# Output projections of a two-layer hybrid encoder: plain 32-bit products in place of three products of rounded halves, with seven weight loads moved to the attention's end

## Chip, cores and metric

The kernel runs on one core of one Trainium2 chip. The metric is the device time of one execution in microseconds (us); the median of several runs is compared. The profile is one execution, taken by the hardware profiler.

## The reference, cut to what matters

Two layers work on 576 tokens (512 of a prompt, 64 of a running stream) of width 1024. Each layer is a token mixer (attention), an output projection, a layer norm, a router and a mixture of 32 experts, and a second layer norm:

```python
for layer in range(DEPTH):                                   # DEPTH = 2
    # layer 0: forgetting and stick-breaking heads; layer 1: latent attention
    y = o.reshape(B, S, HEADS * HEAD_DIM) @ w_out            # (576 x 1024) @ (1024 x 1024)
    x = layer_norm(ALPHA * x + y, ln_g[layer, 0], ln_b[layer, 0])
    # top-1 group, then top-2 experts inside it, weights comb
    hid = silu(x @ w_gate[e]) * (x @ w_up[e]) * comb[e]      # 32 experts, hidden width 256
    moe = sum_e(hid @ w_down[e])
    x = layer_norm(ALPHA * x + moe, ln_g[layer, 1], ln_b[layer, 1])
```

All tensors are float32. The change is in `o @ w_out`, once in each layer, and in when the experts' weights are loaded.

## The kernel before

**The program.** Each layer is a row of blocks; all engines meet between two blocks. The attention leaves its result turned round, features on the partitions, in `mix` (seen as `mixT`, 8 tiles `j` of 128 features by 640 token columns). Then `mixer_out_and_mixture` runs one block that holds the output projection, the norm, the router (class `MixOut`) and the mixture (`mixture`). A third block, `combine`, adds the experts' results.

**The output projection.** The tokens are five tiles `t` of 128 rows (the last 64). For each tile, `out_proj(t, ...)` (L1164) makes two PSUM banks of 512 columns, `h` = 0 and 1, each summed over the 8 feature tiles `j`: 16 products a tile, 80 a layer. A product takes a 128 x 128 piece of `mixT` as the stationary operand and a 128 x 512 piece of `w_out` as the moving one. `split_matmul` (L196) makes it from three products of rounded 32-bit halves (type `float32r`): high by high, high by low, low by high. The halves come from `split_hi` on ScalarE (L189) and `split_lo` on VectorE (L193): `mixT` is split a tile at a time into `mix_hi` and `mix_lo`, `w_out` in 16 pieces into `w_hi` and `w_lo`. The first products wait, piece by piece, for `w_lo_done`.

**Behind each tile.** VectorE adds the residual and norms the tile (`add_norm`, after `y_ready`), TensorE turns it round (`turn_x`, L1185) and makes the router's logits (`logits`, L1197); ScalarE stores the tile to `x_d` in DRAM. TensorE's order is written out by hand: the products of tile `t` stand ahead of `turn_x(t - 1)`, and `logits(t - 2)` stands behind the first four products of tile `t`. After the fifth tile come the last logits, the choice of experts and the lists of tokens; then GpSimd gathers, for each block of the mixture, 64 rows of `x_d` by an indirect DMA (L1683).

**The mixture.** Blocks of 64 tokens, one expert each, 32 in a layer here. A block needs its expert's gate and up weights (`w_gu`, 2048 KB) and down weights (`w_dn`, 1024 KB). Both come through a ring of `DEEP` = 6 places each, 18 MB in all. SyncE issues the loads in a fixed order, all on its one queue: block `b` is loaded into place `b % 6` once block `b - 6` has released it (`gu_used`, `dn_used`).

**Who lends what to whom.** Places 0 and 1 of `w_gu` hold `w_out` during the projection. Before the change, places 2 to 5 and four `w_dn` places share their memory with `w_hi`, `w_lo`, `mix_hi`, `mix_lo` and with `small`, the norm's gains and the router's weights. So the ring's first loads wait (`sync` of `MixOut`):

```python
sp.wait_ge(self.w_lo_done, 2 * J)            # w_out has been split: places 0 and 1 are free
prefetch_gate_up(k, sp, layer, [0, 1])
sp.wait_ge(self.y_ready, NT)                 # the last product of the fifth tile
...                                          # w_dn 0 to 3 and w_gu 2 to 4: seven loads
sp.wait_ge(self.logit_done, NT)              # the last logits
prefetch_gate_up(k, sp, layer, [5])
prefetch_down(k, sp, layer, [4, 5])
```

Of the kernel before, what the change touches and what calls it, by code (L numbers as in the profile page):

```python
# [19 lines left out]
P = 128  # L20
# [5 lines left out]
NT = 5  # L26
# [1044 lines left out]
class MixOut:  # L1071
# [7 lines left out]
    def __init__(self, k, c, tag, layer, r):  # L1079
        self.k, self.nc, self.layer, self.r = k, k.nc, layer, r  # L1080
        sb = lambda n, s, d=F32: c.enter_context(k.nc.sbuf_tensor(f"{tag}_{n}", s, d))
        sem = lambda n: new_signal(k, f"{tag}_{n}")
        self.n_p = 64 + (32 if layer == 0 else 0)

        room = k.mix_rooms
        self.w = [k.w_gu[h][0] for h in range(2)]
        self.w_hi, self.w_lo, self.mix_hi, self.mix_lo = room["w_hi"], room["w_lo"], room["mix_hi"], room["mix_lo"]
        small = room["small"][:, :, :].rearrange("p j n -> p (j n)")
        self.g, self.b = small[:, 0:D], small[:, D:2 * D]
        at = 2 * D  # L1090
        self.wr = small[:, at:at + J * (GROUPS + NE)].rearrange("p (j n) -> p j n", j=J)
        at += J * (GROUPS + NE)
        self.br = small[:, at:at + GROUPS + NE]
        self.stats, self.mv = sb("stats", [P, 2, 2, 6]), sb("mv", [P, 2, 4])


        self.neg_g, self.gate, self.gap, self.e_gap, self.den = (sb(n, [P, NT]) for n in "neg_g gate gap e_gap den".split())
        self.e_of, self.turn_f, self.rank, self.place = (sb(n, [P, 2, NT]) for n in "e_of turn_f rank place".split())
        self.flag, self.held = sb("flag", [P, 2, NT]), sb("held", [P, 2, NT])
        self.count = sb("count", [P, NE])  # L1100
        self.lst, self.far, self.tok = (sb(n, [CB, NE]) for n in "lst far tok".split())

        self.p_in, self.mixT_act, self.mixT_dve, self.y_ready, self.y_read, self.steps_s, self.var_done, self.inv_done, self.x_ready = (
            sem(n) for n in "p_in mixT_act mixT_dve y_ready y_read step var_done inv_done x_ready".split())
        self.xt_ready, self.xt_copied, self.logit_mm, self.logit_done, self.out_sem = (
            sem(n) for n in "xt_ready xt_copied logit_mm logit_done out".split())
        self.pad, self.blank, self.w_hi_done, self.w_lo_done = (sem(n) for n in "pad blank w_hi_done w_lo_done".split())
        self.gmax_done, self.gap_done, self.gexp_done, self.egap_done, self.hot_done, self.ranked, self.listed, self.lists_done, self.tokens_ready = (
            sem(n) for n in "gmax_done gap_done gexp_done egap_done hot_done ranked listed lists_done tokens_ready".split())

        self.mixT = k.mix[:, :, :].rearrange("p t d -> p (t d)").rearrange("p (j q) -> p j q", j=J)
        self.xtr = banks(k, 2, 2)
        self.y = lambda t: banks(k, 4 + 2 * (t % 2), 2)
        self.lg = banks(k, 0, 1)
        self.cum = banks(k, 1, 1)[:, 0:(NT + 1) * NE]
        self.lists = banks(k, 0, 1)[0:CB, 256:256 + NE]
# [21 lines left out]
    def sync(self, sp):  # L1138
# [6 lines left out]
        sp.dma_start(self.wr, k.w_r[layer]).then_inc(self.p_in, 16)  # L1145
        sp.dma_start(self.br, k.b_r[layer:layer + 1, :].to_broadcast([P, GROUPS + NE])).then_inc(self.p_in, 16)

        sp.wait_ge(self.w_lo_done, 2 * J)
        prefetch_gate_up(k, sp, layer, [0, 1])

        sp.wait_ge(self.y_ready, NT)
        for n in range(3):
            prefetch_down(k, sp, layer, [n])
            prefetch_gate_up(k, sp, layer, [n + 2])
        prefetch_down(k, sp, layer, [3])

        sp.wait_ge(self.logit_done, NT)
        prefetch_gate_up(k, sp, layer, [5])
# [2 lines left out]
    def tensor(self, pe):  # L1161
        k, nc = self.k, self.nc

        def out_proj(t, first, last):  # L1164
            if first == 0:
                pe.wait_ge(self.mixT_act, t + 1)
                pe.wait_ge(self.mixT_dve, t + 1)
                if t >= 2:
                    pe.wait_ge(self.y_read, t - 1)
            for n in range(first, last):  # L1170
                h, j = n // J, n % J
                if t == 0:
                    pe.wait_ge(self.w_lo_done, n + 1)
                part = lambda a: a[:, t % 2, j, 0:ROWS[t]]
                done = split_matmul(nc, self.y(t)[0:ROWS[t], h * BANK:(h + 1) * BANK], (part(self.mix_hi), part(self.mix_lo)),
                                    (self.w_hi[h][:, j, :], self.w_lo[h][:, j, :]), j == 0, j == J - 1)
            if last == 2 * J:
                done.then_inc(self.y_ready, 1)

# [60 lines left out]
    def scalar(self, act):  # L1240
# [5 lines left out]
                                 self.xtr[:, 0:width * P].rearrange("p (j q) -> p j q", q=P)[:, :, 0:ROWS[t]],  # L1246
                                 ACT.Copy).then_inc(self.xt_copied, 1)

        def copy_mix(t):
            if t >= 2:  # L1250
                act.wait_ge(self.y_ready, t - 1)
            split_hi(nc, self.mix_hi[:, t % 2, :, 0:ROWS[t]], self.mixT[:, :, t * P:t * P + ROWS[t]]).then_inc(self.mixT_act, 1)

        def store(t):
            act.wait_ge(self.x_ready, t + 1)
            act.dma_start(k.x_d[t * P:t * P + ROWS[t], :], k.x[0:ROWS[t], t, :]).then_inc(self.out_sem, 16)

        copy_mix(0)
        copy_mix(1)
        for h in range(2):  # L1260
            act.wait_ge(k.w_out_in[self.layer][h], 16)
            for j in range(J):
                split_hi(nc, self.w_hi[h][:, j, :], self.w[h][:, j, :]).then_inc(self.w_hi_done, 1)
        for t in range(NT):
            if t + 2 < NT:
                copy_mix(t + 2)
            if t >= 1:
                store(t - 1)
                copy(t - 1, J)
# [11 lines left out]
    def vector(self, dve):  # L1281
        k, nc, v = self.k, self.nc, self.nc.vector
        steps = self.steps = Steps(dve, self.steps_s)
        e_of, rank, place, turn_f, flag, held = self.e_of, self.rank, self.place, self.turn_f, self.flag, self.held

        def copy_mix(t):
            dve.wait_ge(self.mixT_act, t + 1)
            if t >= 2:
                dve.wait_ge(self.y_ready, t - 1)
            split_lo(nc, self.mix_lo[:, t % 2, :, 0:ROWS[t]], self.mixT[:, :, t * P:t * P + ROWS[t]],  # L1290
                     self.mix_hi[:, t % 2, :, 0:ROWS[t]]).then_inc(self.mixT_dve, 1)

        def add_norm(t):
            dve.wait_ge(self.y_ready, t + 1)
# [73 lines left out]
                    last = v.tensor_scalar(self.hot_s[:, c_, t, :], k.iota[:, 0:NE], e_of[:, c_, t:t + 1], held[:, c_, t:t + 1], ALU.is_equal, ALU.mult)  # L1368
            last.then_inc(self.listed, 1)

        copy_mix(0)
        copy_mix(1)
        for h in range(2):
            for j in range(J):
                dve.wait_ge(self.w_hi_done, h * J + j + 1)
                split_lo(nc, self.w_lo[h][:, j, :], self.w[h][:, j, :], self.w_hi[h][:, j, :]).then_inc(self.w_lo_done, 1)
        dve.wait_ge(self.p_in, self.n_p)
        for t in range(NT):
            if t + 2 < NT:
                copy_mix(t + 2)  # L1380
            if t >= 2:
                add_bias(t - 2)
            if t == NT - 1:
# [787 lines left out]

def mixer_out_and_mixture(k, layer, r):

    with ExitStack() as c:
        sb = lambda n, s: c.enter_context(k.nc.sbuf_tensor(f"mix{layer}_{n}", s, F32))
        w_hi, w_lo = [sb(f"w_hi{h}", [P, J, BANK]) for h in range(2)], [sb("w_lo0", [P, J, BANK])]
        k.mix_rooms = {"w_hi": w_hi, "w_lo": w_lo, "small": sb("small", [P, J - 2, 2 * EH])}
        w_lo.append(sb("w_lo1", [P, J, BANK]))  # L2180
        k.mix_rooms["mix_hi"], k.mix_rooms["mix_lo"] = sb("mix_hi", [P, 2, J, P]), sb("mix_lo", [P, 2, J, P])
    with ExitStack() as c:

        room = k.xT[:, :, :].rearrange("p j n -> p (j n)")
# [112 lines left out]
```

## Time and profile before

| | us |
|---|---|
| median of 3 runs | 1491.33 (1490.42 to 1494.95) |
| the profiled execution's own time | 1488.06 |
| its span, first to last instruction | 1486.2 |
| TensorE busy | 1200.4 (81% of the span) |
| VectorE / ScalarE / GpSimd busy | 675.6 / 434.9 / 238.0 |
| layer 0: output projection, first product to the last | 370.90 to 435.40 |
| layer 0: mixture's first block begins | 471.80 |

The span is cut into stages with different limits, so the shares of the whole say little; what a stage is worth is read from its own stretch. Times in the trace are counted from the span's start. A "busy" TensorE is not TensorE at its peak: a matrix instruction's time holds its way through the array, and the next one starts before it ends, so a pace is read from start to start. One 32-bit product that is not split shows as two matrix instructions of the same shape.

### The profile page before, as it was taken

How to read it: one execution, taken by the hardware profiler on the slowest of the kernel's cores; microseconds unless marked ns; L12 is line 12 of the kernel's file. 1: busy time of each engine (PE TensorE's matmuls, PEld its weight loads, DVE VectorE, ACT ScalarE, POOL GpSimd, SP SyncE). 2: the span in 40 equal slices, each digit the busy share in tenths (PEclk: the TensorE clock that was granted, in tenths of full speed). 3: DMA queues.
4: the chain of work that ended last, by engine and by line, in shares of the span. 5: the costliest groups of instructions: out<-in, count | busy, mean ns of one | idle time of the engine just before them, and what ended most of it. 6: DMA issues, size and time to landing. Idle time of an engine off the chain costs nothing. (4 is left out here: it accounts for less than half of the span.)

```text
span 1486.2 us, 24147 instructions
## 1 busy us (share of the span) xinstructions
PE 1200.4 (81%) x8148; PEld 829.6 (56%) x8148; DVE 675.6 (45%) x1855; ACT 434.9 (29%) x985; POOL 238.0 (16%) x370
## 2 busy tenths in 40 slices
PE   6887888996994998778479699999799499777750
PEld 4766677774873554434245567676587355444420
DVE  4455664444563442222164355556656345222217
ACT  3455664335200211101022144444621021101102
POOL 1111112222012222111100000000001223112116
PEclk9999999998995999999779899999999599999985
DMA  4222123422539999999560210000033999999945
GB/s 164 75 62 72 30 95 103 160 61 77 213 142 368 376 360 380 379 373 398 189 221 1 92 70 15 29 16 15 29 133 135 366 374 355 358 378 388 394 191 189
DMA packets 61382, 290.80 MB, mean 196 GB/s; under 512 B 12689, under 2 KB 23121, under 8 KB 44257
## 3 DMA queue, kind: packets, MB, share of 16 engines
q1 hardware_dynamic: 49408, 265.90, 48.5%
q0 software_dynamic: 10560, 18.90, 4.0%
q10 hardware_dynamic: 1312, 4.72, 0.8%
q8 instruction: 56, 0.92, 0.3%
q14 instruction: 46, 0.37, 0.1%
HBM read 275.91 MB, written 29.29 MB: 205 GB/s over the span
## 5 line engine op out<-in xcount | busy, mean ns | idle before, releaser
L1745 PE MATMUL psum<-w_gu,moe_xgT 128*64 128x256 f32 x1968 | 259.8, 408 | 71.9 <-DMA w_gu<-in_w_gate_up 54.4
L1745 PEld LDWEIGHTS psum<-w_gu,moe_xgT 128*64 128x64 f32 x1968 | 153.8, 145 | 162.3 <-issue 115.2
L199 PE MATMUL psum<-x_hi,ab_w_hi 128*128 128x288 f32 x384 | 125.5, 327 | 7.4 <-ACT ab_k_tok L723 4.7
L1792 ACT ACTIVATE moe_silu<-psum 64x256 f32<-64x256 f32 x64 | 24.2, 378 | 338.8 <-PE psum L1745 294.1
L1816 DVE COPY moe_xgT<-psum 128x512 f32<-128x512 f32 x64 | 44.3, 692 | 164.1 <-PE psum L1735 163.2
L201 PE MATMUL psum<-x_hi,ab_w_lo 128*128 128x288 f32 x384 | 115.4, 301 | 0.0
L200 PE MATMUL psum<-x_lo,ab_w_hi 128*128 128x288 f32 x384 | 115.4, 300 | 0.0
L1694 POOL DMA_INDIRECT y_d<-mix,moe_slots x60 | 55.5, 925 | 363.5 <-DVE mix L1829 357.5
L1762 PE MATMUL psum<-w_dn,moe_hidT 128*64 128x512 f32 x352 | 85.1, 604 | 2.2 <-issue 2.2
L1824 DVE COPY moe_hidT<-psum 128x128 f32<-128x128 f32 x64 | 18.7, 292 | 144.3 <-PE psum L1753 142.8
L199 PEld LDWEIGHTS psum<-x_hi,ab_w_hi 128*128 128x128 f32 x384 | 74.3, 193 | 13.5 <-issue 11.8
L1797 ACT ACTIVATE mix<-psum 64x512 f32<-64x512 f32 x64 | 37.7, 589 | 134.8 <-PE psum L1762 134.8
L200 PEld LDWEIGHTS psum<-x_lo,ab_w_hi 128*128 128x128 f32 x384 | 74.1, 193 | 3.8 <-issue 2.4
L201 PEld LDWEIGHTS psum<-x_hi,ab_w_lo 128*128 128x128 f32 x384 | 73.7, 192 | 0.0
L199 PE MATMUL psum<-mix_w_hi,mix_mix_hi 128*128 128x512 f32 (+1 forms) x160 | 65.0, 406 | 9.7 <-DVE mix_w_lo L193 9.7
L1829 DVE COPY mix<-psum 64x512 f32<-64x512 f32 x64 | 44.4, 694 | 52.4 <-PE psum L1762 52.4
L632 PE MATMUL psum<-ab_kT,ab_q 128*128 128x128 f32 (+4 forms) x160 | 64.5, 510 | 4.2 <-DVE cum_tok L361 2.5
L780 ACT ACTIVATE mla_probs<-mla_score,mla_small 128x128 f32<-128x128 f32 (+4 forms) x80 | 48.3, 603 | 58.0 <-DVE mla_small L901 57.0
L201 PE MATMUL psum<-mix_w_hi,mix_mix_lo 128*128 128x512 f32 (+1 forms) x160 | 63.5, 397 | 0.0
L200 PE MATMUL psum<-mix_w_lo,mix_mix_hi 128*128 128x512 f32 (+1 forms) x160 | 63.5, 397 | 0.0
L1683 POOL DMA_INDIRECT mix<-x_d,moe_tokens x54 | 51.0, 945 | 61.0 <-issue 58.7
L632 PE MATMUL psum<-mla_kh,mla_q 96*128 96x128 f32 (+4 forms) x160 | 59.7, 479 | 0.9 <-DVE mla_q L872 0.9
(307 smaller groups left out, 2182.3 us busy)
## 6 DMA issues: line engine op xcount, KB each, us to landing
w_gu<-in_w_gate_up SPq DMA_DIRECT2D x54, 2048.0 KB, 34.9
w_dn<-in_w_down SPq DMA_DIRECT2D x44, 1024.0 KB, 36.8
xT<-in_w_down SPq DMA_DIRECT2D x20, 1024.0 KB, 40.1
w_gu<-in_w_gate_up SPq DMA_DIRECT2D x10, 1536.0 KB, 40.6
w_gu<-in_w_out SPq DMA_DIRECT2D x4, 2048.0 KB, 8.5
combine_ys<-y_d SPq DMA_DIRECT2D x16, 512.0 KB, 8.2
xT<-in_w_gate_up SPq DMA_DIRECT2D x10, 512.0 KB, 42.8
xT<-cum_d SPq DMA_DIRECT2D x8, 544.0 KB, 6.8
```

The lines of the kernel that those rows point to most:

```text
L199: nc.tensor.matmul(dst, r32(ah), r32(bh), start=first, stop=False)
L200: nc.tensor.matmul(dst, r32(ah), r32(bl), start=False, stop=False)
L201: return nc.tensor.matmul(dst, r32(al), r32(bh), start=False, stop=last)
L632: last = nc.tensor.matmul(slot(u)[0:rows, 0:min(width, BANK)], q, key[:, 0:min(width, BANK)], start=True, stop=True)
L780: nc.scalar.activation(at_unit(probs, u)[0:rows], at_unit(score, u)[0:rows], ACT.Exp, scale=-1.0, bias=small[0:rows, u % NT, 0:1], accum_o ...
L1683: pool.indirect_dma_start(out=xg[n], out_offset=None, in_=k.x_d[:, :], in_offset=bass.IndirectOffsetOnAxis(ap=idx, axis=0), bounds_check=T ...
L1694: pool.indirect_dma_start(out=k.y_d[:, :], out_offset=bass.IndirectOffsetOnAxis(ap=idx, axis=0), in_=yo[n], in_offset=None, bounds_check=2 ...
L1745: last = nc.tensor.matmul(gu(s)[h * CB:(h + 1) * CB, 0:EH], xgT[:, s, j, :], gate_up_tile(k.w_gu[n], j)[:, h * EH:(h + 1) * EH], start=(j ...
L1762: last = nc.tensor.matmul(y(s)[h * CB:(h + 1) * CB, :], hidT[:, s, j, :], w_dn[n][:, j, h * BANK:(h + 1) * BANK], start=(j == 0), stop=(j ...
L1797: nc.scalar.activation(yo[n][:, 0:BANK], y(s)[0:CB, :], ACT.Copy).then_inc(y_act, 1)
L1816: nc.vector.tensor_copy(xgT[:, s, :, :].rearrange("p j q -> p (j q)"), xtr(s)).then_inc(xgT_ready, 1)
L1829: nc.vector.tensor_copy(yo[n][:, BANK:D], y(s)[CB:P, :]).then_inc(y_dve, 1)
```

## The change

Each product of the output projections becomes one plain 32-bit product of `mixT` and `w_out` as they lie. The splits of both, their buffers and their semaphores go. `small` moves into the sixth `w_gu` place. Three `w_gu` places (2 to 4) and four `w_dn` places (0 to 3) are therefore free from the attention's end, and their seven loads are issued at the start of the block, behind the small loads. Places 0 and 1 hold `w_out` until the last product, so their loads wait for `y_ready` of the fifth tile. The last three places are loaded as before.

```diff
@@ MixOut.sync (SyncE)
         sp.dma_start(self.br, k.b_r[layer:layer + 1, :].to_broadcast([P, GROUPS + NE])).then_inc(self.p_in, 16)
 
-        sp.wait_ge(self.w_lo_done, 2 * J)
+        for n in range(3):
+            prefetch_gate_up(k, sp, layer, [n + 2])
+            prefetch_down(k, sp, layer, [n])
+        prefetch_down(k, sp, layer, [3])
+
+        sp.wait_ge(self.y_ready, NT)
         prefetch_gate_up(k, sp, layer, [0, 1])
-
-        sp.wait_ge(self.y_ready, NT)
-        for n in range(3):
-            prefetch_down(k, sp, layer, [n])
-            prefetch_gate_up(k, sp, layer, [n + 2])
-        prefetch_down(k, sp, layer, [3])
 
         sp.wait_ge(self.logit_done, NT)
         prefetch_gate_up(k, sp, layer, [5])
@@ MixOut.tensor (TensorE)
         def out_proj(t, first, last):
-            if first == 0:
-                pe.wait_ge(self.mixT_act, t + 1)
-                pe.wait_ge(self.mixT_dve, t + 1)
-                if t >= 2:
-                    pe.wait_ge(self.y_read, t - 1)
+            if first == 0 and t >= 2:
+                pe.wait_ge(self.y_read, t - 1)
             for n in range(first, last):
                 h, j = n // J, n % J
-                if t == 0:
-                    pe.wait_ge(self.w_lo_done, n + 1)
-                part = lambda a: a[:, t % 2, j, 0:ROWS[t]]
-                done = split_matmul(nc, self.y(t)[0:ROWS[t], h * BANK:(h + 1) * BANK], (part(self.mix_hi), part(self.mix_lo)),
-                                    (self.w_hi[h][:, j, :], self.w_lo[h][:, j, :]), j == 0, j == J - 1)
+                if t == 0 and j == 0:
+                    pe.wait_ge(k.w_out_in[self.layer][h], 16)
+                done = nc.tensor.matmul(self.y(t)[0:ROWS[t], h * BANK:(h + 1) * BANK], self.mixT[:, j, t * P:t * P + ROWS[t]],
+                                        self.w[h][:, j, :], start=(j == 0), stop=(j == J - 1))
@@ MixOut.scalar (ScalarE)
-        copy_mix(0)
-        copy_mix(1)
-        for h in range(2):
-            act.wait_ge(k.w_out_in[self.layer][h], 16)
-            for j in range(J):
-                split_hi(nc, self.w_hi[h][:, j, :], self.w[h][:, j, :]).then_inc(self.w_hi_done, 1)
         for t in range(NT):
-            if t + 2 < NT:
-                copy_mix(t + 2)
             if t >= 1:
                 store(t - 1)
                 copy(t - 1, J)
@@ MixOut.vector (VectorE)
-        copy_mix(0)
-        copy_mix(1)
-        for h in range(2):
-            for j in range(J):
-                dve.wait_ge(self.w_hi_done, h * J + j + 1)
-                split_lo(nc, self.w_lo[h][:, j, :], self.w[h][:, j, :], self.w_hi[h][:, j, :]).then_inc(self.w_lo_done, 1)
         dve.wait_ge(self.p_in, self.n_p)
         for t in range(NT):
-            if t + 2 < NT:
-                copy_mix(t + 2)
             if t >= 2:
                 add_bias(t - 2)
```

On TensorE, where layer 0's attention ends (L657, L472) and the projection begins, these rows stood before; names `mix_w_hi`, `mix_mix_hi` and so on are the halves:

```order
L657 MATMUL psum<-ab_probsT,ab_v_all 64x64 x10
L472 UNCONDITIONAL_BRANCH
L1726 UNCONDITIONAL_BRANCH
L199 MATMUL psum<-mix_w_hi,mix_mix_hi 128x512
L200 MATMUL psum<-mix_w_lo,mix_mix_hi 128x512
L201 MATMUL psum<-mix_w_hi,mix_mix_lo 128x512
```

At the same place there stand now, on to the second tile's turn (L1179) and the first logits (L1191):

```order
L657 MATMUL psum<-ab_probsT,ab_v_all 64x64 x10
L472 UNCONDITIONAL_BRANCH
L1692 UNCONDITIONAL_BRANCH
L1169 MATMUL psum<-w_gu,mix 128x512 x32
L1179 MATMUL psum<-ident,x 128x128 x8
L1169 MATMUL psum<-w_gu,mix 128x512 x4
L1191 MATMUL psum<-w_gu_0,xT 128x36 x8
```

Each trio has become one product that reads `mix` and `w_out` (in `w_gu`) themselves; the order of the tiles, turns and logits is the same.

On SyncE's queue, from the last small load of the block to the ring's last place, these loads stood before (`w_gu_0` are `w_gu` places 2 to 5; the last places lie in `xT`):

```order
L1146 DMA mix_small<-in_b_r 128x36
L1038 DMA w_gu<-in_w_gate_up 128x4096 x2
L1050 DMA w_dn<-in_w_down 128x2048
L1038 DMA w_gu_0<-in_w_gate_up 128x4096
L1050 DMA w_dn<-in_w_down 128x2048
L1038 DMA w_gu_0<-in_w_gate_up 128x4096
L1050 DMA w_dn<-in_w_down 128x2048
L1038 DMA w_gu_0<-in_w_gate_up 128x4096
L1050 DMA w_dn<-in_w_down 128x2048
L1038 DMA w_gu_0<-in_w_gate_up 128x3072
L1038 DMA xT<-in_w_gate_up 128x1024
L1050 DMA xT<-in_w_down 128x2048 x2
```

And now:

```order
L1145 DMA w_gu_0<-in_b_r 128x36
L1038 DMA w_gu_0<-in_w_gate_up 128x4096
L1050 DMA w_dn<-in_w_down 128x2048
L1038 DMA w_gu_0<-in_w_gate_up 128x4096
L1050 DMA w_dn<-in_w_down 128x2048
L1038 DMA w_gu_0<-in_w_gate_up 128x4096
L1050 DMA w_dn<-in_w_down 128x2048 x2
L1038 DMA w_gu<-in_w_gate_up 128x4096 x2
L1038 DMA w_gu_0<-in_w_gate_up 128x3072
L1038 DMA xT<-in_w_gate_up 128x1024
L1050 DMA xT<-in_w_down 128x2048 x2
```

The two loads of places 0 and 1 have moved from ahead of the seven others to behind them; the waits that stand between these rows are those of the diff.

## Rows read from the trace of the kernel before

**Rows 1.** The page: DMA busy tenths in 40 slices of the span.

```profile
DMA  4222123422539999999560210000033999999945
```

**Rows 2.** Stretches of both layers: engines' busy time, granted clock, DMA share, GB/s.

```profile
core 0: us, PE busy (x) PEld busy (x) DVE busy (x) ACT busy (x) POOL busy (x), PEclk, DMA share, GB/s
366.70:370.90 4.20, 0.00 (x0) 0.03 (x1) 3.11 (x4) 4.20 (x7) 1.18 (x3) 0.58 0.95 396
370.90:435.40 64.50, 64.50 (x314) 51.78 (x315) 39.10 (x100) 11.87 (x18) 6.10 (x4) 0.97 0.40 151
435.40:461.77 26.37, 14.36 (x86) 13.26 (x84) 18.85 (x102) 4.30 (x14) 1.52 (x1) 0.57 0.97 398
461.77:471.80 10.03, 1.08 (x8) 0.96 (x9) 0.69 (x1) 0.00 (x0) 6.95 (x8) 0.50 1.02 350
...
481.20:709.00 227.80, 195.89 (x1463) 107.36 (x1462) 74.06 (x195) 33.44 (x64) 50.29 (x54) 0.97 1.01 379
1073.31:1077.51 4.20, 0.00 (x0) 0.03 (x1) 3.11 (x4) 4.20 (x7) 1.17 (x3) 0.58 0.68 242
1077.51:1141.98 64.47, 64.47 (x314) 51.72 (x315) 39.09 (x100) 11.87 (x18) 6.10 (x4) 0.97 0.26 102
```

**Rows 3.** Who waited for whom, 481 to 709: total us, times, longest.

```profile
PE psum L1745 <- DMA w_gu<-in_w_gate_up: 27.3, 12, 4.4
```

**Rows 4.** Timeline where layer 0's projection begins: start, us, engine, line.

```profile
365.23 0.80 PE L657 MATMUL psum<-ab_probsT,ab_v_all 128*64 128x64 f32 x20 [0.55 <-issue]
...
366.70 2.00 ACT L189 ACTIVATE mix_mix_hi<-mix 128x1024 fp32r<-128x1024 f32 x2 [2.42 <-PEq L472]
...
368.61 8.42 ACT L189 ACTIVATE mix_w_hi<-w_gu 128x512 fp32r<-128x512 f32 x16
...
370.90 0.77 PE L199 MATMUL psum<-mix_w_hi,mix_mix_hi 128*128 128x512 f32 x1 [4.87 <-DVE mix_w_lo L193]
...
376.65 0.39 PE L199 MATMUL psum<-mix_w_hi,mix_mix_hi 128*128 128x512 f32 x1
...
379.82 0.81 SPq L1038 DMA_DIRECT2D w_gu<-in_w_gate_up  x2
...
382.77 0.39 PE L199 MATMUL psum<-mix_w_hi,mix_mix_hi 128*128 128x512 f32 x1
```

**Rows 5.** Two matrix instructions of `combine`'s plain products, 13 starts apart.

```profile
782.16 0.59 PE L2136 MATMUL psum<-mix,xT 128*128 128x512 f32 x1
...
787.74 0.59 PE L2136 MATMUL psum<-mix,xT 128*128 128x512 f32 x1
```

**Rows 6.** Stretch in which the granted clock was low, columns as in Rows 2.

```profile
367.39:374.21 6.82, 3.31 (x8) 2.69 (x9) 6.42 (x9) 6.82 (x13) 0.49 (x2) 0.50 0.97 397
```

**Rows 7.** SyncE's timeline after the projection: the ring's loads.

```profile
435.40 0.33 SPq L1050 DMA_DIRECT2D w_dn<-in_w_down  x1
...
450.18 0.33 SPq L1038 DMA_DIRECT2D w_gu<-in_w_gate_up  x1
...
451.03 0.91 SPq L1050 DMA_DIRECT2D xT<-in_w_down  x2
```

**Rows 8.** GpSimd's timeline: the first gather.

```profile
461.77 1.20 POOL L1683 DMA_INDIRECT mix<-x_d,moe_tokens  x1 [21.75 <-issue]
```

**Rows 9.** TensorE's timeline where the mixture begins.

```profile
469.79 1.08 PE L1735 MATMUL psum<-ident,mix 64*128 64x64 f32 x8 [9.96 <-DMA mix<-x_d,moe_tokens]
471.80 6.03 PE L1745 MATMUL psum<-w_gu,moe_xgT 128*64 128x256 f32 x32 [0.93 <-issue]
```

**Rows 10.** DMA issues of three short stretches (from 461.7, 725, 451.6): us to landing.

```profile
mix<-x_d,moe_tokens POOLq DMA_INDIRECT x6, 9.7
...
y_d<-mix,moe_y_idx POOLq DMA_INDIRECT x2, 2.9
...
xT<-in_w_down SPq DMA_DIRECT2D x1, 1024.0 KB, 29.7
```

**Rows 11.** SyncE's timeline: the first place that a block releases.

```profile
477.86 0.33 SPq L1038 DMA_DIRECT2D w_gu<-in_w_gate_up  x1
```

More of the change, by code:

```diff
@@ L1083, in __init__ @@
         self.n_p = 64 + (32 if layer == 0 else 0)
-        room = k.mix_rooms
         self.w = [k.w_gu[h][0] for h in range(2)]
-        self.w_hi, self.w_lo, self.mix_hi, self.mix_lo = room["w_hi"], room["w_lo"], room["mix_hi"], room["mix_lo"]
-        small = room["small"][:, :, :].rearrange("p j n -> p (j n)")
+        small = k.w_gu[5][0].rearrange("p j n -> p (j n)")
         self.g, self.b = small[:, 0:D], small[:, D:2 * D]
@@ L1101, in __init__ @@
         self.lst, self.far, self.tok = (sb(n, [CB, NE]) for n in "lst far tok".split())
-        self.p_in, self.mixT_act, self.mixT_dve, self.y_ready, self.y_read, self.steps_s, self.var_done, self.inv_done, self.x_ready = (
-            sem(n) for n in "p_in mixT_act mixT_dve y_ready y_read step var_done inv_done x_ready".split())
+        self.p_in, self.y_ready, self.y_read, self.steps_s, self.var_done, self.inv_done, self.x_ready = (
+            sem(n) for n in "p_in y_ready y_read step var_done inv_done x_ready".split())
         self.xt_ready, self.xt_copied, self.logit_mm, self.logit_done, self.out_sem = (
             sem(n) for n in "xt_ready xt_copied logit_mm logit_done out".split())
-        self.pad, self.blank, self.w_hi_done, self.w_lo_done = (sem(n) for n in "pad blank w_hi_done w_lo_done".split())
+        self.pad, self.blank = sem("pad"), sem("blank")
         self.gmax_done, self.gap_done, self.gexp_done, self.egap_done, self.hot_done, self.ranked, self.listed, self.lists_done, self.tokens_ready = (
@@ L1247, in copy @@
                                  ACT.Copy).then_inc(self.xt_copied, 1)
[L1249 to L1252, printed above, removed]
         def store(t):
@@ L1284, in vector @@
         e_of, rank, place, turn_f, flag, held = self.e_of, self.rank, self.place, self.turn_f, self.flag, self.held
[L1286 to L1291, printed above, removed]
         def add_norm(t):
@@ L2176, in mixer_out_and_mixture @@
     with ExitStack() as c:
[L2177 to L2182, printed above, removed]
         room = k.xT[:, :, :].rearrange("p j n -> p (j n)")
```

## The prediction

> **What bounds the kernel now.** The page comes first: its DMA slices are full in two long runs, the two mixtures, and nearly idle elsewhere [rows 1]. The stretches cut one layer into stages [rows 2]. In the mixture (481.20 to 709.00) the DMA share is 1.01 at 379 GB/s while TensorE waits for weights: 27.3 us in 12 waits [rows 3]. So that stage is paced by the stream of weights. In the projection (370.90 to 435.40) TensorE is busy 64.50 of 64.50 us, VectorE 39.10 and ScalarE 11.87: TensorE's pace sets the end. Layer 1 repeats it to within 0.1 us (64.47) [rows 2]. Between the two stand a router of 26.37 us that ends with the first gather, and 10.03 us until the first block [rows 2]; of these, 8.0 us are the gather itself (461.77 to 469.79) [rows 8, 9].
>
> So two questions decide: when does the last product end, and when does the stream of weights start to run without a stop? The stream can't run on before the first block has released a place, since the ring holds 18 MB and no more. In this trace that is at 477.86 [rows 11]. But the ring's last load was issued at 451.5, as the second of a pair, and landed 29.7 us later, at 481.2 [rows 7, 10]. The stream was then 3.3 us behind its ring.
>
> **The change part by part, for one layer.**
>
> The products. A plain product is two matrix instructions. In `combine` the same shape (128 x 128 by 128 x 512, nothing split) starts 13 times in 787.74 - 782.16 = 5.58 us, 0.429 each, so 0.858 a product [rows 5]. A trio of halves costs (382.77 - 376.65) / 9 = 0.680 [rows 4]. 80 products: 68.6 for 54.4, **+14.3 us**. Nothing hides it, as TensorE is the busy engine. The turns and logits between them stay.
>
> The page "FP8 and Floating Point Precision" of the Trainium skill (TensorE Precision Notes) says that a true 32-bit product takes 4 passes through the array. The row of `combine` gives 0.858 / 0.227 (a third of a trio) = 3.8. By four passes of the halves' pace the term would be 80 x (0.907 - 0.680) = +18.1. I go by the row, which has the very shape.
>
> The head. ScalarE begins at 366.70, when the block opens; the first product starts at 370.90, held by the splits [rows 4]. Now it needs only `mixT` and the first half of `w_out`. I let it start at 366.9, 0.2 after the block: **-4.0 us**, between -4.2 and -3.7. Layer 1 has the same 4.20 us [rows 2]. The second half of `w_out` is wanted 8 products later, at 373.8; ScalarE's 16 pieces ran through from 368.61 without a stop, so it read that half from 372.8 [rows 4], and the wait is free. All removed work of ScalarE and VectorE costs nothing more: both were far from full.
>
> The clock. TensorE's last work of the attention ends at 366.0 [rows 4]; from 367.39 to 374.21 the granted clock is 0.50, the 1.2 GHz level, and 8 products take 3.31 us in it [rows 6], for 1.8 at the later pace. Now the engine stands idle 0.9 us rather than 4.9. I take it that the clock stays up: **-1.5 us**. If it falls for a stretch of work as long as before, nothing is won and a little lost; if it is low for the whole 6.8 us, the net is +1.9.
>
> The ring's loads. Seven (10.5 MB, three of 2048 KB and four of 1024) start behind the block's small loads. At 398 GB/s [rows 2] they take 26.3 us of a projection of 70 and more: done long before. The small loads and layer 0's `x` stand ahead of them on the queue; should they still be late, the first tile's sum waits, and its turn stands behind the second tile's 13.7 us of products. Places 0 and 1 lose their early load (379.82 [rows 4]) and go out behind the fifth tile: 4.2 MB, 10.5 us, wanted some 30 us later; if that cover were gone, they would cost their 10.5. The last three places go out 14.8 us behind the last product as before (450.18 - 435.40 [rows 7]), again 10.5 us, so through at about +25.3. The gather goes out at +26.4 and so meets an empty queue.
>
> The gather. It took 8.0 us to the first turn, with six like it at a median of 9.7, on a queue still full of weights. The nearest row of an indirect DMA beside nothing else is the scatter at the mixture's end: 2.9 us [rows 10]. The gain lies between 0 and 5.1; I take **-5.0**, since the queue should be empty.
>
> The stream. Before, it was 3.3 us behind when the first place came free; now it starts at that moment. The gain is at most 3.3 and at least 0: a queue that has run empty pays the delay of its first load, which a running one hides, until the next place comes free. I take **-2.3**. From there on the bytes, the ring and the blocks are the same, and the mixture's end moves as its start does.
>
> The router's 26.4 us stay: VectorE's choice for the first three tiles has 10 us of products to lie under, more than before.
>
> Sum: 14.3 - 4.0 - 1.5 - 5.0 - 2.3 = +1.5 us a layer, **+3.0 us** for two. The profiled execution took 1488.06, which gives 1491.1; it lies 3.3 below the median of the runs, 1491.33, so the median should be **1494.3**. With every bound at its best a layer gets +0.2 (14.3 - 4.2 - 1.5 - 5.1 - 3.3), 1491.7 in all; at its worst +12.5 (14.3 - 3.7 + 1.9), 1516.3.
>
> **The rivals.** 0.3% of the time is 4.5 us, about what a measurement can tell from no change.
>
> *Gathers as late as before.* If the loads of the last three places start later or run slower than reckoned, or the 8 us are the gather's own, the -5.0 falls away: +6.5 a layer, 1504.3. For it: all six gathers of that stretch are slow, and the margin is 1.1 us (26.4 against 25.3). Against it: a scatter of the same kind takes 2.9 on an idle queue. It decides whether DMA is still full at the first gather.
>
> *The clock falls all the same.* It costs the 1.5 and up to 1.9 more: +3.2 a layer with 0.2 lost, 1497.7; +4.9 at the worst, 1501. For it: TensorE is lightly used at the attention's end, and the stretch at the lower level begins 1.4 us after its last work. Against it: the gap of 0.9 us.
>
> *Four passes.* The skill's page makes each product 0.907: 3.9 us a layer more than the row, +10.8 in all, 1502.1. Against it stands the measured pace.
>
> *Faster.* If the mixture's end hung on the bytes that are left at its start, and not on when places come free, the 10.5 MB sent early would take 26.3 us off the stream. Against the +8.8 of a later last product (14.3 - 4.0 - 1.5) that is -17.5 a layer, 1456.3. For it: the stream paces the mixture, and early loads use idle DMA. Against it: before, too, the ring was all but full when the first place came free; 3.3 us are all that could be won. It decides whether places or bytes are short at 477.86.
>
> **How the numbers follow.** Forecast 0.50 (1494.3; its own range 1491.7 to 1495.8); late gathers 0.15; a falling clock 0.22; four passes 0.03; faster 0.10. Within 0.3% is the forecast, 0.50; slower are the next three, 0.40; faster 0.10. The range takes in the forecast, the clock, the four passes and the near half of the late gathers: 1488 to 1504, with 3 us below the best bound for the spread of runs. It leaves out the fast case and the far half of the late gathers, under 2 in 10.
>
> **What would show it.** Two matrix instructions of 128x512 per product, 0.429 from start to start; the first within 0.5 us of the block's opening; full clock through the start; the last product 8.8 us later, counted from the attention's end, than before; the seven loads landed by half of the projection; little DMA just ahead of the first gather, and about 3 us for it; the first release of a place 3 to 4 us later than before; thereafter DMA at 1.0 again and the same waits. Wrong it would be if the products pace other than `combine`'s, if the gather keeps its 8 us, or if the mixture is shorter from the first release to its end by more than 4 us.

## The result, and the profile after

The changed kernel takes 1501.31 us, the median of 6 runs (1493.78 to 1504.50), beside 1490.88 for the kernel before on the same chip: ratio 1.0063, with a 95% interval of 1.0040 to 1.0086. Timed once more beside the first experiments it gave 1497.94 us and 1.0056 (1.0029 to 1.0083). So the change costs 7 to 10 us, 0.6%, where +3.0 us was forecast. The time lies inside the range, but on the other side of the 0.3% that the prediction set as its bound: slower, not the same.

The profiled execution has a span of 1501.4 us, 15.2 more than before. Its DMA slices [rows 1] are now full earlier, in the two projections:

```profile
DMA  4221123422916999999450300000170699999945
```

The stages of both layers, with the columns of [rows 2]: last work of the attention (366.81 to 368.81, and in layer 1 1077.63 to 1081.63), products (369.51 to 446.81; in layer 1 from 1082.33 to 1161.90 in two pieces), router up to the first gather, gather and first block, and from the first release of a place to the last gate product.

```profile
core 0: us, PE busy (x) PEld busy (x) DVE busy (x) ACT busy (x) POOL busy (x), PEclk, DMA share, GB/s
366.81:368.81 2.00, 1.45 (x32) 1.10 (x28) 0.29 (x1) 0.26 (x2) 0.00 (x0) 1.00 0.71 172
369.51:446.81 77.30, 77.30 (x233) 36.52 (x234) 27.59 (x82) 3.07 (x3) 7.25 (x7) 1.00 0.57 229
446.84:473.22 26.38, 13.77 (x86) 12.69 (x86) 18.87 (x102) 4.30 (x14) 1.52 (x1) 0.60 0.82 319
473.23:478.40 5.17, 1.08 (x8) 0.95 (x9) 0.69 (x1) 0.00 (x0) 4.02 (x4) 0.50 0.36 117
484.24:729.00 244.76, 208.69 (x1564) 116.23 (x1566) 77.95 (x201) 34.65 (x66) 53.47 (x59) 0.97 1.00 373
1077.63:1081.63 4.00, 3.45 (x38) 2.75 (x36) 0.29 (x1) 0.48 (x2) 0.00 (x0) 0.50 0.00 0
1082.33:1086.90 4.57, 4.57 (x6) 1.99 (x7) 0.00 (x0) 0.00 (x0) 1.15 (x3) 0.50 0.73 217
1086.90:1161.90 75.00, 75.00 (x229) 35.42 (x228) 27.59 (x82) 3.07 (x3) 6.10 (x4) 1.00 0.41 172
...
1200.21:1445.46 245.25, 211.85 (x1564) 117.71 (x1566) 77.92 (x201) 34.62 (x66) 53.51 (x59) 0.95 0.99 373
```

The same last stage in the kernel before, from its first release in each layer:

```profile
477.86:722.07 244.21, 208.77 (x1564) 116.43 (x1566) 77.89 (x201) 34.68 (x66) 53.50 (x59) 0.97 1.00 374
1184.48:1430.55 246.07, 209.38 (x1564) 116.28 (x1566) 77.89 (x201) 34.68 (x66) 53.52 (x59) 0.96 1.00 372
```

Layer 0 of the changed kernel on TensorE, GpSimd and SyncE: first product, first gather, first turn, first block, first release of a place.

```profile
369.51 1.96 PE L1169 MATMUL psum<-w_gu,mix 128*128 128x512 f32 x4 [0.70 <-PEq L472]
...
473.23 1.20 POOL L1649 DMA_INDIRECT mix<-x_d,moe_tokens  x1 [21.76 <-issue]
...
476.39 1.08 PE L1701 MATMUL psum<-ident,mix 64*128 64x64 f32 x8 [5.11 <-DMA mix<-x_d,moe_tokens]
478.40 1.98 PE L1711 MATMUL psum<-w_gu,moe_xgT 128*64 128x256 f32 x8 [0.93 <-issue]
...
484.24 0.33 SPq L1038 DMA_DIRECT2D w_gu<-in_w_gate_up  x1
```

The products start 0.70 us after the attention's last work for 4.87 before [rows 4]. The gather needs 476.39 - 473.23 = 3.2 us for 8.0 [rows 8, 9]. In the last stage the main wait is as before [rows 3]:

```profile
PE psum L1711 <- DMA w_gu<-in_w_gate_up: 25.3, 12, 3.3
```

The table holds what the study turns on, for each kernel in layer 0 / layer 1. "Last product" (its end) and "release" (of the first place) are counted from the end of the attention's last TensorE work. "Lag" is how long after that release the ring's last load landed (negative: before it). "Stage" runs from the release to the end of the last gate product. All are differences of rows' starts and ends and of landings.

| kernel | ratio (95%) | last product | gather to turn | release | lag | stage |
|---|---|---|---|---|---|---|
| before | 1 | 69.3 / 69.3 | 8.0 / 8.2 | 111.8 / 111.9 | 3.4 / 3.0 | 244.2 / 246.1 |
| changed | 1.0063 | 78.0 / 80.3 | 3.2 / 3.3 | 115.4 / 118.6 | -9.6 / -9.0 | 244.8 / 245.3 |
| again | 1.0056 (1.0029 to 1.0083) | 78.0 / 80.4 | 3.3 / 3.4 | 115.4 / 117.2 | -9.0 / -7.3 | 243.8 / 244.0 |
| late_as_before | 1.0126 (1.0090 to 1.0162) | 78.0 / 78.0 | 8.0 / 8.0 | 119.8 / 120.5 | 3.3 / 3.4 | 244.5 / 244.0 |
| late_all | 1.0269 (1.0248 to 1.0289) | 78.0 / 80.4 | 9.6 / 9.2 | 122.2 / 123.4 | 12.2 / 12.4 | 254.7 / 253.9 |
| before_gather | 1.0018 (1.0002 to 1.0035) | 69.2 / 69.8 | 3.3 / 3.3 | 107.5 / 106.7 | 9.7 / 10.1 | 249.2 / 252.6 |
| half0 | 0.9952 (0.9927 to 0.9977) | 65.1 / 65.1 | 8.0 / 7.7 | 108.1 / 106.5 | 2.7 / 4.3 | 245.0 / 245.4 |
| half0_gather | 0.9955 (0.9937 to 0.9973) | 65.0 / 65.1 | 3.5 / 3.0 | 103.3 / 102.2 | 9.7 / 9.7 | 251.6 / 252.6 |
| delay | 1.0155 (1.0119 to 1.0192) | 83.7 / 84.8 | 3.3 / 3.3 | 121.6 / 121.5 | -9.7 / -7.4 | 241.9 / 246.4 |
| twice0 | 1.0232 (1.0210 to 1.0254) | 91.7 / 94.1 | 3.3 / 3.0 | 129.1 / 130.5 | -8.8 / -8.4 | 241.8 / 247.8 |
| warm_1 | 1.0089 (1.0067 to 1.0111) | 78.0 / 78.0 | 3.2 / 3.1 | 115.8 / 115.8 | -9.8 / -9.8 | 244.4 / 247.1 |

### The profile page after: what moved, and what is told of

Read it like the earlier page. It is cut to its first block and busy times, and to the rows that moved or that the text cites. A ratio compares the mean times of both kernels' runs of the same rounds, so it can differ in the third digit from the quotient of the medians.

```text
span 1501.4 us, 23729 instructions
## 1 busy us (share of the span) xinstructions
PE 1235.0 (82%) x7988; PEld 806.5 (54%) x7988; DVE 646.6 (43%) x1813; ACT 408.6 (27%) x943; POOL 238.1 (16%) x370
## 5 line engine op out<-in xcount | busy, mean ns | idle before, releaser
L1711 PE MATMUL psum<-w_gu,moe_xgT 128*64 128x256 f32 x1968 | 262.9, 412 | 69.2 <-DMA w_gu<-in_w_gate_up 49.4
L1169 PE MATMUL psum<-w_gu,mix 128*128 128x512 f32 (+1 forms) x320 | 142.6, 602 | 1.4 <-PEq L472 1.4
L1169 PEld LDWEIGHTS psum<-w_gu,mix 128*128 128x128 f32 (+1 forms) x320 | 57.2, 182 | 76.3 <-issue 76.2
L1239 ACT ACTIVATE xT<-psum 128x1024 f32<-128x1024 f32 (+1 forms) x10 | 9.0, 895 | 169.5 <-PE psum L1179 169.5
```

Of the source, the lines that this page charges most:

```text
L1169: done = nc.tensor.matmul(self.y(t)[0:ROWS[t], h * BANK:(h + 1) * BANK], self.mixT[:, j, t * P:t * P + ROWS[t]], self.w[h][:, j, :], start ...
L1711: last = nc.tensor.matmul(gu(s)[h * CB:(h + 1) * CB, 0:EH], xgT[:, s, j, :], gate_up_tile(k.w_gu[n], j)[:, h * EH:(h + 1) * EH], start=(j ...
```

## The experiments

### The same kernel again

No edit.

> The changed kernel, nothing edited, profiled a second time. In its first profile 2.8 us of the difference to the kernel before lay ahead of the first changed instruction (attention of layer 0), 2.6 between the first release of layer 0 and the opening of layer 1, 3.6 and 6.7 in the two layers from the block's opening to the first release. Theory A (the stretches that the edit does not touch wander from one execution to the next, and the edit itself costs +1.5 to +3.7 a layer): here the 2.8 or the 2.6 changes by 1 us or more, the stretch of layer 0 from opening to first release stays at 114.8 to within 1 us, and that of layer 1 (117.9 with a low granted clock at its start) moves towards 114.8 if the clock is up there. Theory B (the edit itself costs all of it, say by other places of code and data): 2.8, 2.6, 114.8 and 117.9 come again to within 0.5 us. Ratio to the kernel before by either: 1.004 to 1.009.

Theory A held as far as it was tested. The attention of layer 0 ended 0.2 us earlier than in the profile of before (365.87 for 366.03), where the first profile had +2.8; release 0 came at 115.4 again. From that release to the next attention's end it was 596.9 (597.4 in the first profile, 594.8 before; in delay and twice0, below, 593.1 and 593.7, so this stretch wanders too). Layer 1 did not move all the way: it had the low clock at its start again. Of the first profile's +15.2, then, 2.8 belongs to no edit; layer 0 carries +3.6, layer 1 +6.7, the stretch between them +2.6, the end -0.5.

### The loads as late as before

```
-        for n in range(3):
-            prefetch_gate_up(k, sp, layer, [n + 2])
-            prefetch_down(k, sp, layer, [n])
-        prefetch_down(k, sp, layer, [3])
+        prefetch_gate_up(k, sp, layer, [2, 3])
         sp.wait_ge(self.y_ready, NT)
-        prefetch_gate_up(k, sp, layer, [0, 1])
+        for n, m in enumerate((0, 1, 4)):
+            prefetch_down(k, sp, layer, [n])
+            prefetch_gate_up(k, sp, layer, [m])
+        prefetch_down(k, sp, layer, [3])
```

> The changed kernel with the loads as the kernel before has them in bytes: two places (2 and 3, 4.2 MB) early, the other five places of 2048 KB or 1024 KB behind the last product. Theory A (the early loads buy the gather's 5.0 us and the stream's start, 2.3 forecast, 0.6 to 1.0 read): the first gather takes about 8 us from its issue to the first turn again, the ring's last load lands some 3 us behind the first release of a place, and the kernel is 5.6 to 7.3 us a layer slower than the changed one: ratio to the kernel before 1.014 to 1.016 where the changed one has 1.0063. Rival (the gather is short for another reason, or a later gather is hidden): the gather stays under 5 us or the time moves by less than 2 us a layer, 1.006 to 1.009. Rival (bytes, not places, are what the mixture's stream lacks): 6.3 MB that go out later cost their 15.8 us a layer, 1.027.

The gather is long again, 483.62 - 475.66 = 8.0 us, on GpSimd and TensorE of layer 0:

```profile
475.66 1.20 POOL L1649 DMA_INDIRECT mix<-x_d,moe_tokens  x1 [21.73 <-issue]
...
483.62 1.08 PE L1701 MATMUL psum<-ident,mix 64*128 64x64 f32 x8 [9.90 <-DMA mix<-x_d,moe_tokens]
```

The lag is back at 3.3 us as well, and yet the stage is as short as with a full ring (244.5 and 244.0). Its window in layer 0:

```profile
491.05:735.55 244.50, 208.72 (x1564) 116.41 (x1566) 77.88 (x201) 34.65 (x66) 53.49 (x59) 0.97 1.00 375
```

The kernel is 1.0126 - 1.0063 = 0.0063 to 0.0070 slower than the changed one, 9.4 to 10.4 us or some 5 a layer: the gather's 4.7, and nothing for the stream. Both rivals are off: the gather did not stay short, and late bytes did not cost 15.8 us.

### All loads late

```
+        sp.wait_ge(self.y_ready, NT)
+        prefetch_gate_up(k, sp, layer, [0, 1])
         for n in range(3):
-            prefetch_gate_up(k, sp, layer, [n + 2])
             prefetch_down(k, sp, layer, [n])
+            prefetch_gate_up(k, sp, layer, [n + 2])
         prefetch_down(k, sp, layer, [3])
-        sp.wait_ge(self.y_ready, NT)
-        prefetch_gate_up(k, sp, layer, [0, 1])
```

> The changed kernel with all nine places loaded only behind the last product: beside the run late_as_before, 4.2 MB more go out late, 10.5 us at 398 GB/s. In that run the ring lay some 3 us behind the first release of a place, and from that release to the mixture's end the stage was as long as with a full ring (to the last gate product 244.5 and 244.0 us, in the two profiles of the changed kernel 243.8 to 245.3). Theory A (a lag of about 3 us is free, because the first load after a release takes 8.7 us alone, where a load in a running queue adds 5.3; each us of lag beyond that is paid in full, as DMA never stands still from then on): the gather takes 8 to 10 us, release to last gate product is about 10 us longer, 254, and the kernel is 8 to 10.5 us a layer slower than late_as_before: ratio to the kernel before 1.023 to 1.027 where that had 1.0126. Theory B (lag is made good while the first 14 blocks run at TensorE's pace, so early loads buy the gather alone): 0 to 3 us a layer, 1.0126 to 1.0167, and 244 to 247 again.

Theory A held in its times, not in its reason: a lag of 12.3 us makes the stage 254, some 9.5 longer, and the kernel is 21 us slower than late_as_before. Its windows, from release to last gate product in both layers:

```profile
492.94:747.64 254.70, 213.00 (x1564) 117.59 (x1566) 77.93 (x201) 34.65 (x66) 53.50 (x59) 0.95 1.00 372
1224.13:1478.00 253.87, 212.71 (x1564) 117.38 (x1566) 77.93 (x201) 34.63 (x66) 53.50 (x59) 0.95 1.00 373
```

So a lag of some 3 us costs nothing and the rest is paid. The bytes show why. A row's time by its rate is what DMA moved from the release to the last gate product; the loads issued in that stretch are the same in all kernels, so a surplus is what was still left at the release. It is 244.21 x 374 = 91.3 MB in the kernel before, 244.76 x 373 = 91.3 in the changed one, 244.50 x 375 = 91.7 in late_as_before, and 254.70 x 372 = 94.7 in late_all (in layer 1 91.5, 91.5 and 94.7 for before, changed and late_all). At its release the kernel before had, to within a rounding of some 0.2 MB, no more left to move than the changed one, though its last load landed 3.4 us later. In late_all 3.4 MB more were left, some 9 us at 372 GB/s, and that is what its stage is longer. In the first 3.4 us after the release the kernel before (first row) moved no more than the changed one, whose queue was empty (second row):

```profile
477.86:481.26 3.40, 2.46 (x24) 1.74 (x24) 1.11 (x2) 0.38 (x1) 0.00 (x0) 1.00 0.88 242
484.24:487.64 3.40, 2.46 (x24) 1.74 (x24) 1.11 (x2) 0.38 (x1) 0.00 (x0) 1.00 0.82 251
```

A full queue moved 398 GB/s in [rows 2], 1.35 MB in 3.4 us. So the landing of the last load overstates what is left by some 3 us. The first load after the release agrees. On the empty queue of the changed kernel it needs

```profile
w_gu<-in_w_gate_up SPq DMA_DIRECT2D x1, 2048.0 KB, 8.7
```

and in the kernel before 8.4, no more. In late_all, behind bytes that really were left, the same load takes 17.7.

The page "DMA: Bandwidth & Descriptors" of the Trainium skill (Anatomy of one DMA — SWDGE (gpsimd) path) gives a transfer that GpSimd issues a fixed part of about 2 us beside its bytes. This load is issued by SyncE; the trace agrees in kind and shows more, 8.7 us for 5.3 us of bytes at 398 GB/s, in a stretch in which gathers run beside it.

### The kernel before, with the first gather ahead of the last loads

```
         sp.wait_ge(self.logit_done, NT)
+        sp.wait_ge(self.x_in[0], 16)
         prefetch_gate_up(k, sp, layer, [5])
```

> The kernel before with one wait added: the loads of the last three places (4.2 MB) go out behind the landing of the first gather. Nothing else is changed. Theory A (the gather took 8.0 us because these loads filled the queue): gather to first turn 3.2 to 4 us, the first release of a place 4 to 4.8 us earlier; the three loads land 10 to 14 us after that gather, so about 1 to 4 us behind the release, which costs 0 to 2: 2.5 to 4.8 us a layer won, ratio 0.9935 to 0.9966. Rival (the queue is still full of the seven loads ahead, 10.5 MB that take 26.4 us, as long as the router): the gather takes 6 to 8 us all the same, and the later loads cost what they lose: 0.999 to 1.003. Rival (the later loads stall the fifth block): a wait of TensorE for the last places' weights within 40 us of the first block.

The gather did become short, and the kernel still no faster: the first theory here fell, and so did its rivals as they stood. Layer 0, on GpSimd, TensorE and SyncE, and the stretches while the gather runs and up to the release:

```profile
463.58 1.20 POOL L1684 DMA_INDIRECT mix<-x_d,moe_tokens  x1 [21.76 <-issue]
...
466.87 1.08 PE L1736 MATMUL psum<-ident,mix 64*128 64x64 f32 x8 [5.24 <-DMA mix<-x_d,moe_tokens]
...
466.81 0.33 SPq L1038 DMA_DIRECT2D w_gu<-in_w_gate_up  x1
```

```profile
463.58:466.81 3.23, 0.00 (x0) 0.00 (x0) 0.00 (x0) 0.00 (x0) 2.62 (x3) 0.50 0.41 146
466.81:475.50 8.69, 7.70 (x41) 5.02 (x42) 0.69 (x1) 0.00 (x0) 5.18 (x6) 0.54 0.89 274
```

The release comes 4.3 and 5.2 us earlier, but the lag grows from 3 to 10, and the stage to 249.2 and 252.6: what the gather gave is taken back by a stream whose queue ran dry (DMA share 0.41). Its two stages:

```profile
475.50:724.69 249.19, 211.53 (x1564) 117.22 (x1566) 77.93 (x201) 34.68 (x66) 53.50 (x59) 0.95 1.00 377
1183.42:1436.00 252.58, 212.00 (x1564) 117.11 (x1566) 77.95 (x201) 34.69 (x66) 53.51 (x59) 0.95 1.01 372
```

By time and rate they move 93.9 and 94.0 MB, 2.5 more than before. In the kernel before, the last bytes had just come in when the first place came free, so an earlier release finds them missing. The short gather pays in the changed kernel only because the early loads have taken the bytes out of the way.

### Eight plain products instead of eighty

```
+                if t == 0 and h == 0:
+                    if j == 0:
+                        pe.wait_ge(k.w_out_in[self.layer][h], 16)
+                    done = nc.tensor.matmul(self.y(t)[0:ROWS[t], h * BANK:(h + 1) * BANK], self.mixT[:, j, t * P:t * P + ROWS[t]],
+                                            self.w[h][:, j, :], start=(j == 0), stop=(j == J - 1))
+                    continue
...
-        for h in range(2):
+        for h in (1, 0):
             act.wait_ge(k.w_out_in[self.layer][h], 16)
```

The kernel before, with the first half of the first tile as plain products; meanwhile ScalarE and VectorE split the second half of the weights. The loads of places 0 and 1 wait for the first tile as well.

> The kernel before with 8 products alone as plain ones: the first tile's first half, 8 of 80; all others are trios of rounded halves, and the second half of the weights is split first. Theory A (the head of 4.0 us is worth its length, and a plain product costs 0.178 us more than a trio): the first product starts within 0.3 us of the block's opening, 8 x 0.178 = 1.4 us are given back, so the last product comes 2.6 us earlier from the opening (66.1 for 68.7), and each layer is 2.6 us shorter: -5.2 us, ratio 0.9965; if the clock stays up at the start as well, 1.5 more a layer, 0.9945. Rival (an earlier last product does not move the mixture's end, because the ring's loads or the gathers fill the time): the last product comes earlier, but the first release of a place stays 111.2 behind the opening to within 1 us, ratio 1.000 +- 0.001. Rival (the clock falls for longer where the products start earlier): gain of 1 us a layer or less, 0.999.

TensorE and ScalarE at the start of layer 0:

```profile
368.23 7.11 PE L1176 MATMUL psum<-w_gu,mix 128*128 128x512 f32 x16 [0.70 <-PEq L472]
374.96 0.60 PE L199 MATMUL psum<-mix_w_hi,mix_mix_hi 128*128 128x512 f32 x1
...
373.46 8.45 ACT L189 ACTIVATE mix_w_hi<-w_gu 128x512 fp32r<-128x512 f32 x16 [3.25 <-DMA w_gu<-in_w_out]
```

The head is won without the price of the other 72 products: last product 4.3 us earlier, which is 4.2 of head and 1.5 of clock less 1.4. The lag stays near 3, since all loads behind the last product move along. This kernel is faster than both: 0.9952, near the 0.9945 expected with the clock; the interval holds the 0.9965 without it too, but the first row's 7.11 us for 16 matrix instructions are 0.44 each, near the 0.429 of the full clock. With the gather moved ahead as well it gains nothing more:

> Both of the edits that spoke for themselves: half0 (8 plain products in the first tile, second half of the weights split first; it gave 0.9952) and the last three places loaded behind the first gather's landing. Theory A: the gains add, as they lie one behind the other on the chain from the block's opening to the first release: 0.9887 to 0.992. Rival (the gather's gain is lost in the stream): 0.995 to 0.997.

The edit is that of before_gather. The ratio is 0.9955: release 4 to 5 us earlier, lag 9.7, stage 251.6 and 252.6, so the rival was right, for the reason that before_gather shows.

### A held first product, and a doubled first tile

```
+                if n == 0 and t == 0:
+                    pe.wait_ge(self.held_up, 1)
...
+        for n in range(J):
+            last = nc.scalar.activation(k.xT[:, n, 0:BANK], self.mixT[:, n, 0:BANK], ACT.Copy)
+        last.then_inc(self.held_up, 1)
```

> The changed kernel with its first product held for 8 copies of 128x512 by ScalarE (about 4.2 us, as the splits held it before); the copies go to a room that is written anew before it is read, so the output is the same. Theory A (the head is worth its length): the end comes 4.0 to 4.2 us a layer later, +8.2, ratio to the kernel before 1.0118 where the changed one has 1.0063; with a pause that makes the granted clock fall for a stretch of products, up to 1.9 a layer more, 1.0143. Rival (part of the head is hidden by loads or waits that come later): under 2 us a layer, under 1.009.

The first product starts 4.99 us after the attention, and the clock falls in the pause in both layers. The first products' row, and a window on them in each layer:

```profile
371.32 5.10 PE L1171 MATMUL psum<-w_gu,mix 128*128 128x512 f32 x8 [4.99 <-ACT xT L1250]
```

```profile
371.31:375.00 3.69, 3.68 (x6) 1.65 (x7) 0.00 (x0) 0.00 (x0) 0.00 (x0) 0.61 1.02 414
...
1086.00:1090.50 4.50, 4.50 (x6) 1.92 (x7) 0.00 (x0) 0.00 (x0) 0.00 (x0) 0.50 0.86 316
```

The last product comes 5.7 us later in layer 0: 4.3 of hold and 1.4 of clock. In layer 1, where the changed kernel's profile had the low clock anyway, it comes 4.5 later. The ratio of 1.0155 is above both figures named, 1.0143 being inside its interval; the head is worth its length and the clock's part, and the rival is off.

```
+            order = range(first, last)
+            if t == 0:
+                order = [h * J + j for h in range(2) for _ in range(2) for j in range(J)] if last == 2 * J else []
+            for n in order:
```

> The changed kernel with the first tile's 16 products done twice (the second round starts its sums anew, so the output is the same): 32 more matrix instructions of 128x512 a layer. Theory A (a plain product costs 2 x 0.429 us and nothing hides it): last product 13.7 us later from the opening than the changed kernel's 78.0, first release 13.7 later, and the kernel 27.5 us slower: ratio to the kernel before 1.024 where the changed one has 1.006. Rival (part of the products lies under transfers or under the router of the tile before): 10 us a layer or less, under 1.0195.

From first to last product layer 0 now takes

```profile
367.37:458.40 91.03, 91.03 (x265) 42.60 (x266) 27.61 (x82) 3.07 (x3) 7.25 (x7) 1.00 0.48 194
```

that is 91.03 - 77.30 = 13.73 for 16 products, 0.858 each, and the release moves by the same 13.7 (in layer 1 by 11.9 and 13.3 against the two profiles of the changed kernel). The time moves by 25 to 26 us of 27.5, inside the interval: nothing hides a product.

### Filled gaps ahead of layer 1

```
+                    def fill(n):
+                        for _ in range(n if mla and not more else 0):
+                            nc.tensor.matmul(proj[:, 0:P], k.ident[:], k.ident[:], start=True, stop=True)
                     for u in range(UNITS):
+                        fill(4 if u >= 4 else 0)
...
+                    fill(4)
                     values(p, par, NT - 1)
```

> The changed kernel with 28 small dummy products (128x128, into a bank that nothing reads then) in TensorE's gaps in the last pair of heads of layer 1's attention; no result depends on them. So far, without a pause ahead of the first product, the granted clock was up through the first products in all seven profiles of layer 0, and at 0.5 at the opening in four of seven of layer 1, where it fell in the attention's tail, with TensorE at 60 to 75% there; first to last product then took 79.6 to 79.8 us for 77.3. Theory A (the clock falls because of the gaps in that tail): with the gaps filled layer 1's projection takes 77.3 from first to last product. Rival (the fall has nothing to do with the gaps): 79.7 in about half of the profiles. The time: up to 2.4 us won, up to 3 lost by dummies that stand in the way, so 1.004 to 1.008 to the kernel before; the time alone tells nothing.

> The kernel of warm_1, profiled a second time: 77.3 us from first to last product in layer 1 by theory A, 79.7 in about half of the profiles by the rival.

> The kernel of warm_1, profiled a third time: 77.3 us from first to last product in layer 1 by theory A; if all three are at 77.3 the rival, four of seven, would have done so with a chance of about 1 in 12.

All three profiles have the clock up throughout, and 77.3 us from first to last product in layer 1. The attention's last 8 us in the changed kernel's first profile, and in the first of these:

```profile
1073.63:1081.63 8.00, 5.89 (x62) 4.79 (x62) 1.95 (x8) 2.78 (x8) 0.00 (x0) 0.69 0.00 0
```

```profile
1075.01:1083.01 8.00, 8.00 (x93) 6.70 (x91) 1.23 (x4) 2.87 (x8) 0.00 (x0) 1.00 0.00 0
```

That fits the gaps as what makes the fall possible, but does not show it: the rival, with three of seven projections at 77.3 so far, gives three such profiles a chance of 1 in 12; and over all ten unfilled tails of layer 1, pause behind them or not, the clock stayed up in five, which makes it 1 in 8. The single times of warm_2 and warm_3 were 1503.97 and 1502.68 us. The dummies themselves stand in the attention's way: from release 0 to its end it takes 600.4 to 600.9 us, for 593.1 to 597.4 in the two profiles of the changed kernel, delay and twice0. That eats the gain: 1.0089, where 1.004 to 1.008 was expected.

## Why the prediction was right in part and wrong in its forecast

**Products, head.** Right in mechanism and size: 0.858 a product in place (twice0), a first product 0.04 us behind the block's opening at 369.47, a last product 8.66 us later in layer 0, for 8.8 forecast. Four passes, the rival from the Trainium skill's page "FP8 and Floating Point Precision", would have needed 0.907.

**The gather.** -4.85 us in both layers for -5.0, and late_as_before shows the loads as its cause. The margin reckoned for it (25.3 against 26.4) was too good: the last load landed at 474.67, 1.4 us after the gather's issue, and the gather took 3.0 us to its landing all the same. The seven early loads landed at 412.4, a little behind the half of the projection that was named as a sign.

**The stream** is the step that failed: -2.3 a layer was forecast, about 0 came. The prediction read the landing of the ring's last load, 3.3 us behind the release, as a stream that was 3.3 us behind its ring. By bytes it was not behind: 91.3 MB were left to move at the release with and without the early loads, and the first load behind it took 8.4 us before and 8.1 to 8.7 in the changed kernel. The discount that the text took for the delay of an empty queue's first load went the right way, but that delay was there before as well. In the table, the ten stages with a negative lag took 241.8 to 247.8, 244.7 on average, and the six with a lag of 2.7 to 4.3 took 244.0 to 246.1, 244.9 on average.

**The clock.** Right in layer 0 (1.00 through the start). In layer 1 the rival came true, in both profiles of the changed kernel, not in the gap ahead of the first product but earlier: the clock falls in the attention's tail, where the rival had TensorE lightly used, before the block opens, and in the first profile it stays at 0.50 up to 1086.9. The projection then takes 79.6 and 79.7 us for 77.3, 2.3 and 2.4 more, so that layer got +11.0 where +8.8 was forecast. With a pause ahead of the first product the clock was low at the first products in six layers out of six (before, before_gather, delay); in five it fell in the pause, and in before_gather's layer 1 it was down in the tail already (0.71 over the attention's last 8 us). Without pause and without filling it was up in all seven profiles' layer 0 and at 0.50 in four of seven in layer 1.

**The sum.** 8.7 - 4.9 + 0 = +3.8 a layer at full clock, 7.6 in all, and 10.0 when it falls in layer 1. The two timings gave +10.4 and +7.4. Of the miss of 4.4 to 7.4 us the stream accounts for 2 x 2.3 = 4.6 and the clock for up to 2.4. That the time still lies in the range is in part luck: the room above the forecast was made for a falling clock, late gathers and four passes, not for a stream that gains nothing.

**Faster, by bytes.** Off as a whole, yet not idle: late_all and before_gather show that bytes do set the stage's length once some are left at the release. The kernel before stood on that edge; only the early loads of the change allowed the gather's gain to be taken. The rival's own figure was too large as well: it counted the 10.5 MB that go out earlier and not the 4.2 MB of places 0 and 1 that go out later, which leaves 6.3 MB or 15.8 us a layer for its 26.3.

What stays open is why, without a pause, the low clock was met in layer 1 alone. TensorE was busy for 5.89 of the tail's last 8 us where the clock fell, part of it at the lower clock, and for 5.85 in late_as_before, where it stayed up.

## What to carry to other kernels

Where a stage is fed by a ring, look at both its limits at its start: when the first place comes free and how many bytes are then still under way. Count the bytes: how late the last load lands does not tell, for here it landed 3 us behind the release with next to nothing left to move. An earlier release is worth something only if the bytes keep up. And where only a start-up wait is to be removed, change as few products as fill it: eight plain products took the whole head, the other 72 only paid.

## What the runs showed of the hardware

A 2048 KB load on an idle queue took 8.1 to 8.7 us in the changed kernel's profiles, some 3 more than its bytes at a full queue's rate. In the kernel before, where the load ahead of it landed 3.0 to 3.4 us after its issue, it took 8.4: a landing that late still left no backlog of bytes.

TensorE's clock may fall before the work in question begins, with the same instructions ahead of it in one profile and not in another: in ten unfilled tails of layer 1 it fell in five. The page "TensorE: Matmul & The Clock Gate" of the Trainium skill (What's actually happening) says that a monitor of recent activity sets the clock and that it is not tied to the kernel's start, so that the moment of a change varies between runs; these profiles agree as far as they go, with the clock at 0.50 at layer 1's opening in four of seven profiles without a pause.

The attention of layer 0, ahead of every edit here but with equal instructions, ended between 365.4 and 371.3 us in 13 profiles. A single profile's difference in span, 15.2 us here, is therefore no measure of a change of 0.6%; its stages are.
